# A fused decoder layer on eight cores: the last weight loads are issued only when earlier ones have landed

## The chip, the cores and the metric

The kernel runs as one program on the 8 NeuronCores of a Trainium2 chip. The metric is device time in microseconds (us) of the slowest core. There is no traffic between the cores in it: each computes the whole keys and values that it needs and the outputs of its own 64 tokens. Cores 0 to 3 lie on one die and 4 to 7 on the other.

## The reference, cut to what matters

One decoder layer in float32, for 512 tokens of width 2048 (attention and mLSTM branches side by side, a gated merge, cross-attention to 256 memory rows, a squared-ReLU MLP, a final norm):

```python
h = rms_norm(x, norm_mix);  z = h @ w_in
att = rms_norm(diff_attention(aq, ak, av, lam, slopes), attn_norm) * (1 - lam_init)
hm = rms_norm(mlstm(mq, mk, mv, mi + b_igate, mf + b_fgate), mlstm_norm) * sigmoid(mo)
y = sigmoid(ga) * (att @ w_attn_br) + sigmoid(gm) * (hm @ w_mlstm_br)
x = x + y @ w_out
x = x + cross_attention(rms_norm(x, norm_cross), rms_norm(mem, norm_mem)) @ w_co
x = x + square(relu(rms_norm(x, norm_mlp) @ w_up)) @ w_down      # 2048 -> 8192 -> 2048
return rms_norm(x, norm_final)
```

Nearly all bytes are weights. Every core reads every weight matrix once, and the product with `w_down` is the last large one.

## The kernel before

The host cuts all weights into 256 units of 1 MB, a float32 tile of 128 partitions by 2048 columns each, in the order in which they are used (`w_stream`). A planner (`PLAN`) writes the whole program order out by hand: a list of steps, each with the unit that it reads. TensorE walks through this list; VectorE and ScalarE walk through the same list and do what belongs to each step.

**The loads.** SyncE's queue issues every weight load, one after the other (loop over `u` at line 629; the load itself is line 687, and line 632 is its helper `load`). A unit goes into one of up to 23 slots of a ring in SBUF (`ring`). `PLAN.slots[u]` gives the slot, the unit or stage that must have freed it, and which use (turn) of the slot this is. Before a load SyncE waits for that slot's release, which TensorE signals when its last matmul on the unit is done (`unit_used`, or the bank's `full`). When a load has landed, its 16 DMA engines have each added 1 to the slot's semaphore `w_loaded[slot]`; TensorE waits for 16 times the turn (`loaded(u)`). Nothing but free slots limits how many loads are under way. The last unit, 255, is loaded in two halves of 512 KB, so that its first half can be used sooner.

**The end of the program.** Units 192 to 255 are `w_down`, in four column blocks: 192 to 223, 224 to 239, 240 to 247 and 248 to 255. For each unit TensorE does its matmuls of step `own` (line 770: the 64 tokens of `hid` against the unit, accumulated in `acc0` or `acc1`). After each block VectorE adds the residual (line 1681) and multiplies by the gain (line 1683), ScalarE squares the rows (line 1153) and TensorE sums them (`row_sum`, line 1031). The last step, `finish`, makes one factor per token from the sum (lines 1688, 1202, 1690), scales the second half of the rows (line 1693) and the first (line 1204), and two stores of 256 KB, one of them SyncE's (line 690), write the output.

Of the kernel before, what the change touches and what calls it, by code (L numbers as in the profile page):

```python
# [57 lines left out]
         "branches": 2, "x1": 1, "cmix": 1}  # L58
PASSING = {"x_sum0": (("own", "mbr", 1, 0),), "mweight1": (("own", "abr", 0, 0), ("own", "out", 1, 0)), "w_split": (("own", "abr", 1, 0),)}
SLOTS = EARLY + sum(LATER.values())  # L60
GROUP = 2
GROUPS = KD // GROUP
AHEAD = 3
# [62 lines left out]
class Plan:  # L126
# [10 lines left out]
    def ring(self):  # L137
# [16 lines left out]
        free = [(s, None) for s in range(EARLY)]  # L154
        turns, opened, until = [0] * SLOTS, EARLY, {}
        self.slots, self.opened = [], {}
# [93 lines left out]
    def keys(self, b, through):  # L250
# [3 lines left out]
        for u in range(2):  # L254
            unit = self.unit("w_in", 8 * u, 8, col, 256)
            for group in range(8 // GROUP):
                g = b * GROUPS + u * (8 // GROUP) + group
                self.split(min(g + AHEAD, (through + 1) * GROUPS - 1))
# [155 lines left out]
PLAN = Plan()  # L414
LAST_VALUES = ("values", KD - 1)
LAST_KEY = ("key", 5, 1, 8 // GROUP - 1)

# [13 lines left out]
def hybrid_layer(nc, w_stream, params, lam_rows, tables, x_own, x_all, x_rows, mem_all, out):  # L431
# [4 lines left out]
    def place(name, shape, where=None, dtype=F32):  # L436

        size = (int(np.prod(shape[1:])) * 4 + 31) // 32 * 32
        if where is None:
            where = cursor[0]  # L440
            cursor[0] += size
        return nc.alloc_sbuf_tensor_at(name, shape, dtype, offset=int(where))

    def region(size):
        start = cursor[0]
        cursor[0] += size
        return start
# [38 lines left out]
    r0 = region(8 * KB)  # L486
    w_hi = [place(f"w_hi{b}", [P, GROUP * 256], r0 + 2 * KB * b, F32R) for b in range(AHEAD + 1)]

# [58 lines left out]
    used = {n: sem(f"{n}_used") for n in bank}  # L547
    w_loaded = [sem(f"w_loaded{s}") for s in range(SLOTS)]
    unit_used = sem("unit_used")
# [44 lines left out]
    def down_tiles(ap, k):  # L594

        return ap.unsqueeze(1).broadcast_to([P, k, ap.shape[1]])

    key_units = [unit for step, numbers, _, unit in steps if step == "key"]

    def low_parts(g):  # L600

        slot, first = PLAN.slots[key_units[g]][0], g % (8 // GROUP) * GROUP * 256
        return slice(first, first + GROUP * 256), ring[slot], ring_low[slot]
# [22 lines left out]
    with nc.Block() as block:  # L626

        @block.sync
        def _(sp):

            def load(dst, src, done):
                sp.dma_start(dst, src).then_inc(done, 16)

            def load_x(c):
                load(x_raw[c][:].rearrange("p k t -> p (k t)"), x_all[c], x_loaded[c])

            for u in range(len(PLAN.units)):

                if u == 0:
                    load(vec[:], params, vec_loaded)  # L640
                    load_x(0)
                    load(ring[0][:], w_stream[0], w_loaded[0])
                    load_x(1)
                    load_x(2)
                    continue
                if u == 2:
                    load_x(3)
                    load(x_ext[:].rearrange("p k t -> p (k t)"), x_own, own_loaded)
                    load(dist[:], tables[:, 0:SEQ], tables_loaded)
                    load(masks[:], tables[:, SEQ:], tables_loaded)  # L650
                    load(lam_in[:].rearrange("p a d -> p (a d)"), lam_rows, lam_loaded)
                slot, freed, _ = PLAN.slots[u]
                if freed == "keys":

                    sp.wait_ge(full["key1"], at[LAST_KEY]["key1"] + 1)

                    for c in ((0, 1), (2,), (3,))[slot - PLAN.opened["keys"]]:
                        load(x_nat[c][:].rearrange("p t d -> p (t d)"), x_rows[c], nat_loaded[c])
                elif freed == "x_sum0":
                    sp.wait_ge(x_summed, 1)  # L660
                elif isinstance(freed, str) and freed.startswith("mix"):

                    f = int(freed[3:])
                    sp.wait_ge(full[f"aux{f % 2}"], at[("mix", f)][f"aux{f % 2}"] + 1)
                elif freed == "mweight1":

                    sp.wait_ge(used["aux1"], at[("mweight", 1)]["aux1"] + 1)
                elif freed == "w_split":
                    sp.wait_ge(used["aux1"], at[("weight", HEADS // 2 - 1)]["aux1"] + 1)
                elif freed == "branches":  # L670
                    sp.wait_ge(y_done, 2)
                elif freed == "x1":
                    sp.wait_ge(used["aux1"], at[("norm", "out")]["aux1"] + 1)
                elif freed == "cmix":
                    sp.wait_ge(full["key1"], at[("cmix",)]["key1"] + 1)
                elif freed == "memory":
                    sp.wait_ge(mem_ss_ready, 2)
                elif freed is not None:


                    name, count = PLAN.release[freed]
                    sp.wait_ge(unit_used if name is None else group_used if name == "group" else full[name], count)
                if u == len(PLAN.units) - 1:
                    load(ring[slot][:, 0:UNIT // 2], w_stream[u, :, 0:UNIT // 2], last_half)
                    load(ring[slot][:, UNIT // 2:], w_stream[u, :, UNIT // 2:], w_loaded[slot])
                    continue
                sp.dma_start(ring[slot][:], w_stream[u]).then_inc(w_loaded[slot], 16)  # L687

            sp.wait_ge(rows_scaled[1], 1)
            sp.dma_start(out[:, BLK:], g_rows[:, BLK:]).then_inc(out_stored, 16)  # L690
            sp.wait_ge(out_stored, 32)
# [10 lines left out]
        def _(pe):  # L702
# [7 lines left out]
            def loaded(u):  # L710
                slot, _, turn = PLAN.slots[u]
                pe.wait_ge(w_loaded[slot], 16 * turn)
# [24 lines left out]
            for step, numbers, banks, unit in steps:  # L737
# [9 lines left out]
                elif step == "own":  # L747

                    n, i = numbers
                    kind, _, _, _, nk, width = OWN[n]  # L750
                    acc = f"acc{n % 2}"
                    src, (ready, count) = inputs(kind, n)
# [1044 lines left out]
```

## Time and profile before

| | |
|---|---|
| median of 2 runs | 894.73 us (894.13 to 895.32) |
| the profiled execution's own time | 892.15 us |
| span of its slowest core, 2 | 890.3 us |
| spans of its cores 0 to 7 | 883.2, 889.1, 890.3, 885.9, 888.6, 883.1, 884.4, 890.3 us |
| mean granted TensorE clock of core 2 | 0.992 |
| busy on core 2 | PE 745.3 us (84%), DVE 191.7 us (22%), ACT 151.1 us (17%) |
| moved by DMA on core 2 | 281.65 MB, mean 316 GB/s |
| weight loads | 255 of 1024 KB and 2 of 512 KB, median 32.8 us from issue to landing (1024 KB) |

The page of the profile gives busy times by engine and, in 40 slices of the span, the busy share of each engine, the mean busy share of the 16 DMA engines and the bytes that they moved per second. The trace also answers for one stretch: which instruction started when and what it had waited for, how long loads took from issue to landing, and how busy the DMA engines were.

### The profile page before, as it was taken

What the parts mean: (1) busy time and instruction counts of PE and PEld (TensorE: products, weight loads), DVE (VectorE), ACT (ScalarE), POOL (GpSimd) and SP (SyncE); (2) the same over time, 40 slices, a digit from 0 to 9 for tenths busy, and PEclk for the clock granted to TensorE, in tenths of its full rate; (3) what the DMA queues carried; (4) which work ended last, traced back from release to release, by engine and by line L of the source; (5) the groups of instructions that cost most, each with busy time, mean ns of one, the idle gap of its engine ahead of it and who ended that gap; (6) DMA issues with size and microseconds to landing.
All of it is one profiled execution on the core that took longest, in us unless ns stands there. A gap on an engine that the chain in (4) does not pass through costs nothing.

```text
span 890.3 us, 9390 instructions; the slowest of 8 cores (883.1 to 890.3 us)
## 1 busy us (share of the span) xinstructions
PE 745.3 (84%) x4094; PEld 399.2 (45%) x4094; DVE 191.7 (22%) x337; ACT 151.1 (17%) x256; POOL 2.1 (0%) x7
## 2 busy tenths in 40 slices
PE   5999999999998999999999897666665866666565
PEld 3656553746375888346545432111111411123355
DVE  4766433242315222511011200000000000000000
ACT  6524302131213222440001100000000100000000
POOL 0000000000000000000000000000000000000000
PEclk9999999999999999999999999999999999999999
DMA  9974949997989999999999999999999999999995
GB/s 283 332 259 137 321 144 313 340 343 253 325 282 314 344 343 341 323 343 343 342 330 343 340 344 333 342 341 342 340 337 342 343 338 337 341 342 342 330 342 181
DMA packets 39496, 281.65 MB, mean 316 GB/s; under 512 B 4384, under 2 KB 4640, under 8 KB 5536
## 3 DMA queue, kind: packets, MB, share of 16 engines
q1 hardware_dynamic: 39024, 278.70, 92.7%
q10 hardware_dynamic: 432, 2.36, 0.9%
q8 instruction: 32, 0.52, 0.2%
q14 instruction: 8, 0.07, 0.0%
HBM read 280.51 MB, written 0.52 MB: 316 GB/s over the span
## 4 chain that ended last, share of the span: by engine, by line
PE 55%; DMA 41%; DVE 1%; SPq 1%; issue 1%; ACT 1%; DVEq 0%
DMA ring<-w_stream 41%; PE acc L770 18%; PE key L836 5%; PE key L837 5%; PE key L838 5%; PE fold L930 3%; PE key L980 3%; PE key L996 3%; PE acc L767 2%; PE aux L910 1%; PE aux L911 1%; PE aux L912 1%; PE fold L785 1%; PE key L910 1%; SPq L687 1%
## 5 line engine op out<-in xcount | busy, mean ns | idle before, releaser
L770 PE MATMUL acc<-ring,hid 128*64 128x128 f32 (+2 forms) x1024 | 126.6, 387 | 66.7 <-DMA ring<-w_stream 64.5
L770 PE MATMUL acc<-ring,normT 128*64 128x512 f32 (+1 forms) x576 | 127.8, 577 | 51.6 <-DMA ring<-w_stream 51.6
L770 PEld LDWEIGHTS acc<-ring,hid 128*64 128x64 f32 x1024 | 62.0, 137 | 125.7 <-DMA ring<-w_stream 91.8
L770 PEld LDWEIGHTS acc<-ring,normT 128*64 128x64 f32 x576 | 37.4, 136 | 136.8 <-DMA ring<-w_stream 78.4
L770 PE MATMUL acc<-ring,h_ext 128*64 128x512 f32 x384 | 87.1, 597 | 0.0
L836 PE MATMUL key<-xg_hi,w_hi 128*128 128x512 f32 x192 | 78.5, 409 | 6.0 <-DVE ring_low L1468 6.0
L837 PE MATMUL key<-xg_lo,w_hi 128*128 128x512 f32 x192 | 77.0, 401 | 0.0
L838 PE MATMUL key<-xg_hi,ring_low 128*128 128x512 f32 x192 | 76.1, 396 | 0.0
L1169 ACT ACTIVATE part<-acc 128x512 f32<-128x512 f32 (+1 forms) x17 | 9.9, 585 | 235.4 <-PE acc L770 235.4
L770 PEld LDWEIGHTS acc<-ring,h_ext 128*64 128x64 f32 x384 | 25.8, 136 | 52.9 <-issue 52.9
L836 PEld LDWEIGHTS key<-xg_hi,w_hi 128*128 128x128 f32 x192 | 36.7, 191 | 23.3 <-issue 9.0
L1681 DVE TENSOR_TENSOR y_rows<-acc,x_rows 128x128 f32<-128x128 f32 (+2 forms) x4 | 1.7, 425 | 191.1 <-PE acc L770 191.1
L1468 DVE TENSOR_TENSOR ring_low<-ring,w_hi 128x512 fp32r<-128x512 f32 x48 | 31.8, 688 | 46.6 <-ACT w_hi L1136 46.5
L1460 DVE TENSOR_TENSOR relu<-relu,rs_own 128x512 f32<-128x512 f32 x8 | 5.5, 693 | 166.8 <-ACT relu L1185 166.8
L838 PEld LDWEIGHTS key<-xg_hi,ring_low 128*128 128x128 f32 x192 | 36.9, 192 | 8.5
L837 PEld LDWEIGHTS key<-xg_lo,w_hi 128*128 128x128 f32 x192 | 36.8, 192 | 7.6 <-issue 0.2
L1136 ACT ACTIVATE w_hi<-ring 128x512 fp32r<-128x512 f32 x48 | 28.5, 623 | 50.3 <-PE key L838 39.5
L1153 ACT ACTIVATE sq<-y_rows 128x128 f32<-128x128 f32 (+2 forms) x4 | 1.7, 417 | 179.0 <-DVE y_rows L1681 179.0
L930 PE MATMUL fold<-ring,mixed 128*64 128x128 f32 (+1 forms) x384 | 30.9, 312 | 0.0
L980 PE MATMUL key<-memg,ring 128*128 128x256 f32 x128 | 28.6, 381 | 0.0
L770 PE MATMUL acc<-ring,yT 128*64 128x512 f32 x128 | 28.6, 596 | 0.0
L996 PE MATMUL key<-ring,memg 128*128 128x512 f32 x64 | 28.4, 597 | 0.0
(236 smaller groups left out, 664.8 us busy)
## 6 DMA issues: line engine op xcount, KB each, us to landing
ring<-w_stream SPq DMA_DIRECT2D x255, 1024.0 KB, 32.8
x_raw<-x_all SPq DMA_DIRECT2D x4, 1024.0 KB, 13.9
x_nat<-x_rows SPq DMA_DIRECT2D x4, 1024.0 KB, 15.3
memg<-mem_all ACTq DMA_DIRECT2D x2, 1024.0 KB, 15.7
ring<-w_stream SPq DMA_DIRECT2D x2, 512.0 KB, 28.8
x_ext<-x_own SPq DMA_DIRECT2D x1, 608.0 KB, 22.0
masks<-tables SPq DMA_DIRECT2D x1, 434.0 KB, 23.0
dist<-tables SPq DMA_DIRECT2D x1, 256.0 KB, 21.2
```

Source lines behind the costliest of these rows:

```text
L767: ins = nc.tensor.matmul(bank[acc][0:EXT, :], src[:, k, :], w, start=k == 0, stop=k == nk - 1)
L770: ins = nc.tensor.matmul(bank[acc][e * TOK:(e + 1) * TOK, 0:half], src[:, k, :], w[:, e * half:(e + 1) * half], start=k == 0, stop=k == nk ...
L836: nc.tensor.matmul(bank[f"key{m}"][:], hi, xg_hi[:, k, :], start=k == 0, stop=False)
L837: nc.tensor.matmul(bank[f"key{m}"][:], hi, xg_lo[:, k, :], start=False, stop=False)
L838: ins = nc.tensor.matmul(bank[f"key{m}"][:], lo, xg_hi[:, k, :], start=False, stop=k == KD - 1)
L910: nc.tensor.matmul(dst, x_hi, wT_hi[:, t, columns], start=t == 0, stop=False, skip_group_check=True)
L930: ins = nc.tensor.matmul(bank[name][e * TOK:(e + 1) * TOK, p * width:(p + 1) * width], mixed[k % 4][:, first + h, :], weights(unit)[:, at_ ...
L980: ins = nc.tensor.matmul(bank[f"key{m}"][:, 0:MEM], weights(unit)[:, j * 256 + m * P:j * 256 + (m + 1) * P], memg[:, k, :], start=k == 0, ...
L996: ins = nc.tensor.matmul(bank[f"key{m}"][:], memg[:, k, m * P:(m + 1) * P], weights(unit)[:, j * BLK:(j + 1) * BLK], start=k == 0, stop=k ...
L1136: nc.scalar.activation(w_hi[g % (AHEAD + 1)][:], raw[:, place_of], ACT.Copy).then_inc(split_hi, 1)
L1169: nc.scalar.activation(part[n % 2][0:rows, 0:cols], bank[acc][0:rows, 0:cols], ACT.Copy, scale=root).then_inc(used[acc], 1)
L1468: tt(low[:, place_of], raw[:, place_of], w_hi[g % (AHEAD + 1)][:].bitcast(F32), ALU.subtract).then_inc(split_lo, 1)
```

## The change

Three places in SyncE's order of loads are now tied to landings. For the last 40 units (216 to 255) SyncE, before it issues unit u, also waits until unit u-3 has landed whole, that is on all 16 DMA engines. For the last 10 (246 to 255) it also waits for unit u-2. The slot waits stay as they were. The order, the sizes and the slots of the loads and all work of the other engines are the same.

```diff
@@ -58,6 +58,7 @@
 SLOTS = EARLY + sum(LATER.values())
+IN_FLIGHT = ((40, 3), (10, 2))
 GROUP = 2
 GROUPS = KD // GROUP
 AHEAD = 3
@@ -680,6 +681,10 @@
                     name, count = PLAN.release[freed]
                     sp.wait_ge(unit_used if name is None else group_used if name == "group" else full[name], count)
+                for left, most in IN_FLIGHT:
+                    if len(PLAN.units) - u <= left:
+                        slot_before, _, turn = PLAN.slots[u - most]
+                        sp.wait_ge(w_loaded[slot_before], 16 * turn)
                 if u == len(PLAN.units) - 1:
                     load(ring[slot][:, 0:UNIT // 2], w_stream[u, :, 0:UNIT // 2], last_half)
                     load(ring[slot][:, UNIT // 2:], w_stream[u, :, UNIT // 2:], w_loaded[slot])
```

## Rows read from the trace of the kernel before

**Rows 1.** The page's 40 slices of core 2: DMA share in tenths, GB/s.
```profile
DMA  9974949997989999999999999999999999999995
GB/s 283 332 259 137 321 144 313 340 343 253 325 282 314 344 343 341 323 343 343 342 330 343 340 344 333 342 341 342 340 337 342 343 338 337 341 342 342 330 342 181
```

**Rows 2.** Spans by core; 2 and 7 are slowest, 3 neighbours 2.
```profile
core 2: 890.3 us, clock 0.992
core 3: 885.9 us, clock 0.991
...
core 7: 890.3 us, clock 0.993
```

**Rows 3.** The chain that ended last, shares of the span by line.
```profile
DMA ring<-w_stream 41%; PE acc L770 18%; PE key L836 5%; PE key L837 5%; PE key L838 5%; PE fold L930 3%; PE key L980 3%; PE key L996 3%; PE acc L767 2%; PE aux L910 1%; PE aux L911 1%; PE aux L912 1%; PE fold L785 1%; PE key L910 1%; SPq L687 1%
```

**Rows 4.** Loads issued from 731 to 856 us: count, size, median us to landing.
```profile
ring<-w_stream SPq DMA_DIRECT2D x39, 1024.0 KB, 34.1
```

**Rows 5.** SyncE's waits from 720 to 860 us: total, times, longest us.
```profile
SPq L687 <- PE acc L770: 67.0, 32, 8.1
```

**Rows 6.** TensorE in order of time: unit 216 (start, duration, idle before, releaser).
```profile
763.92 1.94 PE L770 MATMUL acc<-ring,hid 128*64 128x512 f32 x8 [1.20 <-DMA ring<-w_stream]
```

**Rows 7.** The same: units 246, 250, 253, then 254 and 255 together.
```profile
858.20 1.97 PE L770 MATMUL acc<-ring,hid 128*64 128x128 f32 x32 [1.50 <-DMA ring<-w_stream]
...
870.45 1.97 PE L770 MATMUL acc<-ring,hid 128*64 128x128 f32 x32 [1.06 <-DMA ring<-w_stream]
...
878.83 1.97 PE L770 MATMUL acc<-ring,hid 128*64 128x128 f32 x32 [0.49 <-DMA ring<-w_stream]
881.24 3.71 PE L770 MATMUL acc<-ring,hid 128*64 128x128 f32 x64 [0.44 <-DMA ring<-w_stream]
```

**Rows 8.** Stretches of core 2; last: clock, DMA share, GB/s.
```profile
764.00:858.00 94.00, 58.51 (x520) 31.83 (x520) 2.23 (x4) 1.23 (x4) 0.00 (x0) 1.00 1.00 339
...
870.00:875.00 5.00, 3.50 (x60) 3.26 (x62) 0.00 (x0) 0.00 (x0) 0.00 (x0) 1.00 0.97 307
875.00:880.00 5.00, 3.58 (x62) 3.09 (x60) 0.00 (x0) 0.00 (x0) 0.00 (x0) 1.00 0.59 239
880.00:885.00 5.00, 4.51 (x80) 4.02 (x75) 0.00 (x1) 0.00 (x0) 0.00 (x0) 1.00 0.07 29
```

**Rows 9.** The same stretches of core 3.
```profile
764.00:858.00 94.00, 59.77 (x568) 35.91 (x565) 2.23 (x4) 1.23 (x4) 0.00 (x0) 0.98 1.00 340
...
870.00:875.00 5.00, 2.73 (x46) 2.41 (x46) 0.00 (x0) 0.00 (x0) 0.00 (x0) 1.00 0.86 263
875.00:880.00 5.00, 4.54 (x84) 4.30 (x82) 0.00 (x0) 0.00 (x0) 0.00 (x0) 1.00 0.12 51
```

**Rows 10.** The two half loads of unit 255: issue duration, first, last; time to landing.
```profile
L632 SPq DMA_DIRECT2D ring<-w_stream x2: 2655/2656/2658, 853.0 to 855.7; - x2
...
DMA to landing us min/median/max: 28.1/28.8/29.5
```

**Rows 11.** In order of time: SyncE's output store (start, duration).
```profile
887.25 0.35 SPq L690 DMA_DIRECT2D out<-g_rows  x1
```

**Rows 12.** A load's issue at 81.17 us, with no other under way: start, duration.
```profile
81.17 0.33 SPq L687 DMA_DIRECT2D ring<-w_stream  x1
```

**Rows 13.** That load (stretch 81 to 82 us): median us to landing.
```profile
ring<-w_stream SPq DMA_DIRECT2D x1, 1024.0 KB, 4.7
```

**Rows 14.** Another with none under way (issued 216 to 217.5 us).
```profile
ring<-w_stream SPq DMA_DIRECT2D x1, 1024.0 KB, 6.2
```

**Rows 15.** The load behind it, one ahead (issued 218 to 219.5 us).
```profile
ring<-w_stream SPq DMA_DIRECT2D x1, 1024.0 KB, 8.2
```

**Rows 16.** Three loads of 221 to 227 us, two or three ahead of each.
```profile
ring<-w_stream SPq DMA_DIRECT2D x3, 1024.0 KB, 9.6
```

**Rows 17.** Core 2 from 227 to 240 us, columns as in rows 8.
```profile
227.00:240.00 13.00, 13.00 (x64) 4.54 (x62) 4.62 (x10) 3.90 (x6) 0.00 (x0) 1.00 1.00 328
```

## The prediction

> **What bounds the kernel now.** I read the spans first [rows 2]: cores 2 and 7 end together, core 3 ends 4.4 us earlier. Then the slices [rows 1]: from about 310 us on the DMA share is at 9 tenths or more in every slice but the last, at 323 to 344 GB/s. The chain that ended last [rows 3] is 41% weight loads, against 18% for the costliest matmul line. So in its second half the kernel runs at the rate at which weights arrive, and a change at the tail acts through the landing of the last load.
>
> How the loads run there: a load issued after 731 us lands 34.1 us later [rows 4]. A unit is 1.0486 MB, which at 339 GB/s [rows 8] is 3.09 us, so 34.1 / 3.09 = 11 loads are under way. SyncE waits for freed slots [rows 5] and is far ahead of the data. TensorE needs 1.94 us for a unit and then idles 1.20 us for the next landing [rows 6].
>
> The part to look at is the drain. Unit 255 was issued as two halves; the second, issued at 855.7 us, landed 28.1 us later, at 883.8 [rows 10]. But the DMA share fell long before: 0.97, then 0.59, then 0.07, which is about one engine of 16 [rows 8]. A load has landed only when its slowest engine is through, so the 16 engines are at different units: most are done near 875 us and one or a few work on to 883.8. The mean engine time left unused from 870 to 883.8 is 5 x 0.03 + 5 x 0.41 + (3.8 - 5 x 0.07) = 5.65 us. The lag also grows. From unit 216 at 763.92 us to unit 246 at 858.20 [rows 6, 7] the slowest engine took 94.28 / 30 = 3.143 us per unit; the mean over the engines is 3.09. And it is no fixed weakness of that engine: as the others finish, units come faster, 2.41 us from unit 253 to 254 [rows 7], and bytes per busy engine rise from 339 to 239 / 0.59 = 405 GB/s for the whole set. What the idle engines leave, the busy ones of this core and its neighbour take.
>
> **The change part by part.** Nothing is added but waits, on SyncE alone. Queued behind them are further weight loads and, after the last, the output store at 887.25 [rows 11], by when all loads have long landed. TensorE is reached only through landings. The issue itself costs 0.33 us where nothing blocks it [rows 12], against 3.09 us per unit.
>
> 1. *Slots.* Covered at no cost: with 3 loads under way a slot has been free for some 8 units when it is wanted. If this cover were gone it would be the 1.94 us of matmuls, still under 3.09.
>
> 2. *Going from 11 loads to 3, at unit 216.* The engines that lead run dry until unit 213 has landed on the slowest. I put this at about 3 us (a lead of 5 to 8 us is cut to two units less the time that a new load needs beyond its transfer: 6.18 - 2.1 = 4.1). That lead I infer from the shares in [rows 8]: 5.65 us on average over the slowest. The 2.1 us is 4.7 us for a lone load [rows 13] less 1.0486 MB at 405 GB/s, 2.59 us. The slowest engine is never without work, and goes at about 2.6 us per unit instead of 3.14 in these 3 us: it gains 3 x (1 - 2.6 / 3.14) = 0.5 us. The rest of the leaders' idle time is lost or goes to the neighbour.
>
> 3. *Units 216 to 245 with 3 under way.* The slowest engine no longer falls behind, as the others are held to its pace: 30 x (3.143 - 3.09) = 1.6 us gained.
>
> 4. *Going from 3 to 2, at unit 246.* As step 2, one unit less of lead: 0.5 us gained.
>
> 5. *The neighbour's pauses.* Core 3 is some microseconds ahead, so its two pauses fall elsewhere in time, and this core may run at up to 405 GB/s instead of 339 for 3 us in each: 2 x 3 x (1 - 339 / 405) = 1.0 us gained.
>
> 6. *The drain.* Before, the last 9 units and their landing took 883.8 - 858.2 = 25.6 us, fast because the other engines were done. Now all engines finish nearly together, so this bonus is mostly gone: 9 x 3.09 = 27.8, less what core 3 leaves when it ends 4.4 us earlier [rows 2], 4.4 x 0.16 = 0.7: 27.1. That is 1.5 us lost.
>
> 7. *TensorE's tail.* Before, it ended unit 255 at 881.24 + 3.71 = 884.95 [rows 7], 1.15 us after the landing, since units 254 and 255 came faster than it worked. With 1.5 us between half units it ends one half unit, 3.71 / 4 = 0.93 us, after the landing: 0.2 gained.
>
> 8. *Issuing late.* This is the cost that the trace does not show directly. With 2 under way, a new load must be back within two units' time, 6.18 us. A lone load took 4.7 us in a quiet stretch and 6.2 in a busy one [rows 13, 14]; one issued behind another took 8.2 [rows 15]. The lower bound is 0 (4.7 is under 6.18). The upper is 8.2 / 2 = 4.1 us per unit: 10 x 1.01 = 10.1 us. I take the row for a busy stretch with a wake of 0.1: (6.2 + 0.1) / 2 = 3.15, so 10 x 0.06 = 0.6 us lost. For 3 under way the nearest rows are 9.6 / 3 = 3.20 us per unit [rows 16], which is also 1.0486 MB at 328 GB/s [rows 17]; but there the DMA share is 1.00, so the engines were never without work, and the lower rate is not one of late issue. Bounds 0 and 30 x 0.11 = 3.3 us; I take 0.2.
>
> For step 8 there is a rule that speaks against the change. A lone load of this trace took 4.7 us at best [rows 13]. The Trainium skill, HBM Reference, Latency, puts an HBM access at 0.2 us on average and 2 us under high load; an estimate from it is 4.7 + 1.8 = 6.5 us for a lone load beside full traffic, 3.25 us per unit with two under way, and the last ten units would lose 1.6 us where the row of 6.2 us gives 0.6.
>
> Sum: -0.5 - 1.6 - 0.5 - 1.0 + 1.5 - 0.2 + 0.6 + 0.2 = -1.5 us, a span of 888.8 instead of 890.3. The profiled execution took 892.15 by its own time, 1.85 more than its span; the median of the runs is 894.73, 2.6 above that. The same difference on the median gives 893.2 us.
>
> **The rivals.**
>
> *The drain becomes full* (chance 0.14). If what the held engines leave always reaches the lagging ones, here or on the neighbour, nearly all of the 5.65 us comes back, less the 1 to 1.5 us of lead that two loads still allow: 4.2 to 4.7 us, about 890.3. For it speaks that the packets do go faster when others stop (405 against 339). Against it: 405 is only 1.19 times 339, so while most engines of both cores are held together, capacity is lost; at 870 to 875 us core 3 is at 0.86 and core 2 at 0.97 [rows 8, 9].
>
> *Two loads are too few* (0.22, the one that ends slower). At the issue of units 246 to 255 the engines run dry before the next load reaches them, and with a new slowest engine for each unit every unit costs its maximum. It decides from the point where a load's way from issue to landing exceeds two units' time, 6.18 us, by more than the gain of 2.3 us over ten units, that is at 6.6 us. Midway between 3.15 and 4.1 us per unit it costs 10 x 0.535 = 5.35 us, with half of the 3.3 us for three loads 7.0, less the gain of 2.3: +4.7, about 899.4. At both upper bounds 13.4 - 2.3 = 11.1, 905.8; even this is under 2% (17.9 us). The rows of 6.2 and 8.2 us speak for it, 4.7 and the share of 1.00 against.
>
> *The waits do nothing that counts* (0.18). The slowest engine keeps its own pace, the leaders only wait longer, and they come to the end with the rest of their lead gone: 894.2 to 895.2, about 894.7. Against it speaks that landings sped up to 2.41 us when others ended.
>
> *A small gain as summed* holds the remaining 0.46, from 891.7 to 894.2.
>
> **How the numbers follow.** The likeliest is 893.2 us; its own range is 891.7 to 894.2. To leave out no more than 2 in 10, the range takes in most of the full drain below (889.5) and most of the slower case above (899.0). About 2% is what a measurement of this kernel can tell from no change: 876.8 and 912.6 us. Below the first lies nothing that a rival gives, as 5.65 us is all that the drain holds; I leave 0.01. Above the second lies more than both upper bounds of step 8; I leave 0.02. Within 2%: 0.97.
>
> **What would show it right or wrong.** Steps 2 to 4: loads to landing near 9 us instead of 34.1 for units 216 to 245, near 6 for the last ten; the unit pace between TensorE's matmuls from 216 to 246 at 3.09 instead of 3.143; the DMA share a little under 1.00 with GB/s near 339. Step 6: the DMA share at 0.9 or more until some 2 us before the last landing, and no stretch at 0.07. Step 8 is wrong if the last ten units come at over 3.25 us each, or if GB/s falls under 320 in units 216 to 245. The whole is wrong if idle engines give nothing to the slowest.

## The result, and the profile after

The changed kernel is slower: 897.12 us (median of 30 runs) against 893.12 us of the kernel before on the same chips, a ratio of 1.0045 with a 95% interval of 1.0035 to 1.0055, or 4.0 us. A second comparison on another chip gave 1.0039 (1.0018 to 1.0061). Forecast were 893.2 against 894.73 us, a gain of 1.5 us. Chips differ by about 1% in this kernel, so only ratios to the kernel before on the same chip are compared below.

The profiled execution has a span of 892.7 us on core 7. The spans of the cores that are compared below:

```profile
core 2: 891.7 us, clock 0.987
...
core 5: 891.4 us, clock 0.990
...
core 7: 892.7 us, clock 0.986
```

The page's slices of core 7, to be read beside [rows 1], which are of core 2: the last three slices are 344, 294 and 202 GB/s where 330, 342 and 181 stood.

```profile
DMA  9973959997989999999999999999999999999995
GB/s 270 333 269 121 320 171 319 339 346 251 318 289 313 339 345 341 323 339 346 342 330 342 337 344 331 344 336 346 337 341 340 342 338 327 326 341 340 344 294 202
```

SyncE's waits on core 7 from 740 to 885 us have a new releaser. It used to wait for TensorE to free a slot [rows 5]; now it waits 40 times for a landing, the longest 23.9 us, while 11 loads drain to three (line 687 is the new wait; columns: total, times, longest us):

```profile
SPq L687 <- DMA ring<-w_stream: 133.9, 40, 23.9
```

So the change does what it says. The loads of 752 to 847 us and of 846 to 879 us on core 7, count, size and median us to landing (two answers; 34.1 before [rows 4]):

```profile
ring<-w_stream SPq DMA_DIRECT2D x30, 1024.0 KB, 9.2
...
ring<-w_stream SPq DMA_DIRECT2D x9, 1024.0 KB, 6.7
```

TensorE on core 2 in order of time, in the answers for 751 to 763.5 us and 844 to 890 us. The first row begins at unit 213 and holds three; then come unit 216, units 245 to 247, unit 254 and the two halves of 255. To be compared with [rows 6, 7], and with two rows of before that follow in the next fence, for units 213 and 245.

```profile
752.78 7.07 PE L775 MATMUL acc<-ring,hid 128*64 128x512 f32 x24 [2.15 <-DMA ring<-w_stream]
760.44 1.94 PE L775 MATMUL acc<-ring,hid 128*64 128x512 f32 x8 [0.60 <-DMA ring<-w_stream]
...
849.54 1.97 PE L775 MATMUL acc<-ring,hid 128*64 128x128 f32 x32 [0.48 <-DMA ring<-w_stream]
854.27 1.97 PE L775 MATMUL acc<-ring,hid 128*64 128x128 f32 x32 [2.77 <-DMA ring<-w_stream]
856.74 1.97 PE L775 MATMUL acc<-ring,hid 128*64 128x128 f32 x32 [0.51 <-DMA ring<-w_stream]
...
881.70 1.97 PE L775 MATMUL acc<-ring,hid 128*64 128x128 f32 x32 [0.93 <-DMA ring<-w_stream]
883.94 1.09 PE L775 MATMUL acc<-ring,hid 128*64 128x128 f32 x16 [0.27 <-DMA ring<-w_stream]
885.19 1.09 PE L775 MATMUL acc<-ring,hid 128*64 128x128 f32 x16 [0.16 <-DMA ring<-w_stream]
```

```profile
754.67 1.94 PE L770 MATMUL acc<-ring,hid 128*64 128x512 f32 x8 [0.92 <-DMA ring<-w_stream]
...
854.74 1.97 PE L770 MATMUL acc<-ring,hid 128*64 128x128 f32 x32 [0.53 <-DMA ring<-w_stream]
```

From these rows, on core 2:

| stretch | before, us | after, us | difference |
|---|---|---|---|
| unit 213 to 216 (loads drain from 11 to 3) | 9.25 | 7.66 | -1.6 |
| unit 216 to 245 (three under way) | 90.82, 3.132 per unit | 89.10, 3.072 per unit | -1.7 |
| unit 245 to 254 (two under way) | 26.50, 2.94 per unit | 32.16, 3.57 per unit | +5.7 |
| unit 254 to TensorE's end of unit 255 | 3.71 | 4.58 | +0.9 |

The sum is +3.2 us. (The profiled execution had reached unit 213 1.9 us sooner, so its core 2 ends only 1.4 us later.) The first half of the change gains 3.3 us and the second loses 6.5. How large the first row is depends on the unit that it starts from, since unit 213 came late after the change: from unit 212 (751.81 us before, 748.69 after) to 216 the gain is 0.4 us and not 1.6. The landings of all eight cores give 1.0 us on average from unit 212 to 216. The pause itself is short on core 2: the mean share of the 16 engines fell to 0.92 and 0.80 for 2 us each, which is 0.6 us of idle time.

```profile
752.00:754.00 2.00, 1.22 (x4) 0.43 (x6) 0.00 (x0) 0.00 (x0) 0.00 (x0) 0.81 0.92 258
754.00:756.00 2.00, 2.00 (x8) 0.62 (x6) 0.00 (x0) 0.00 (x0) 0.00 (x0) 0.50 0.80 279
```

Stretches of core 2 (columns as in [rows 8]) show the second half's loss: with three under way 336 GB/s, with two 302 at a DMA share of 0.93.

```profile
764.00:849.00 85.00, 55.19 (x478) 31.05 (x474) 2.23 (x4) 1.23 (x4) 0.00 (x0) 0.98 0.98 336
849.00:882.00 33.00, 19.70 (x300) 17.52 (x300) 0.58 (x2) 0.40 (x2) 0.00 (x0) 0.95 0.93 302
```

One thing more differs: TensorE's clock. On core 5 the last 64 matmuls (units 254 and 255) took 5.38 us, where core 2 of before took 3.71 [rows 7], and the granted clock from 880 to 886 us was 0.72 of full speed, a mixture of its two levels of 2.4 and 1.2 GHz, after a wait of 4.26 us for data (TensorE in order of time, then the stretch):

```profile
880.48 5.38 PE L775 MATMUL acc<-ring,hid 128*64 128x128 f32 x64 [4.26 <-DMA ring<-w_stream]
```

```profile
880.00:886.00 6.00, 5.38 (x64) 5.14 (x64) 0.09 (x1) 0.00 (x0) 0.00 (x0) 0.72 0.18 73
```

All four cores of this die, 4 to 7, took 5.14 to 5.38 us for these 64 matmuls, and core 7, the slowest core of the execution, is one of them. The same matmuls of core 7 before and after:

```profile
881.17 3.71 PE L770 MATMUL acc<-ring,hid 128*64 128x128 f32 x64 [0.50 <-DMA ring<-w_stream]
```

```profile
882.08 5.14 PE L775 MATMUL acc<-ring,hid 128*64 128x128 f32 x64 [2.59 <-DMA ring<-w_stream]
```

They begin 0.9 us later and end 2.3 us later, so 1.4 of the 2.4 us by which core 7's span grew lie in the lower clock. The next slowest core, 2, ends 1.0 us before core 7 without this loss, so the clock can have cost this execution 1.0 us at most.

### The profile page after: what moved, and what is told of

Its sections match the earlier page's. It is cut to its first block, busy times and chain, and to the rows that moved or that the text cites. A ratio compares the mean times of both kernels' runs of the same rounds, so it can differ in the third digit from the quotient of the medians.

```text
span 892.7 us, 9430 instructions; the slowest of 8 cores (883.7 to 892.7 us)
## 1 busy us (share of the span) xinstructions
PE 749.5 (84%) x4094; PEld 403.9 (45%) x4094; DVE 191.7 (21%) x337; ACT 151.1 (17%) x256; POOL 2.1 (0%) x7
## 4 chain that ended last, share of the span: by engine, by line
PE 55%; DMA 41%; SPq 1%; DVE 1%; issue 1%; ACT 0%; DVEq 0%
DMA ring<-w_stream 41%; PE acc L775 19%; PE key L841 5%; PE key L842 5%; PE key L843 5%; PE fold L935 3%; PE key L985 3%; PE key L1001 3%; PE acc L772 2%; SPq L692 1%; PE aux L916 1%; PE aux L915 1%; PE aux L917 1%; PE fold L790 1%; PE key L915 1%; PE aux L887 1%
## 5 line engine op out<-in xcount | busy, mean ns | idle before, releaser
L775 PE MATMUL acc<-ring,hid 128*64 128x128 f32 (+2 forms) x1024 | 131.5, 401 | 66.8 <-DMA ring<-w_stream 64.6
L775 PEld LDWEIGHTS acc<-ring,hid 128*64 128x64 f32 x1024 | 67.1, 145 | 126.5 <-DMA ring<-w_stream 93.9
```

What stands on the lines that cost most here:

```text
L775: ins = nc.tensor.matmul(bank[acc][e * TOK:(e + 1) * TOK, 0:half], src[:, k, :], w[:, e * half:(e + 1) * half], start=k == 0, stop=k == nk ...
```

## The experiments

The theory (A): two loads are too few to keep the rate up, every unit pays for it, and three are enough. The rivals: (B) a hold costs once, in the pause in which nothing is issued, whatever number it then allows; (C) TensorE's lower clock in the long waits is a part of the loss; (D) three loads cost per unit too. Later A was split: A1, a lone load's way is longer than two units' time; A2, two are too few because the refill comes late, in steps of a whole unit; A3, 2 MB under way are too little in any step.

**Three for the last 40 units.**

```diff
-IN_FLIGHT = ((40, 3), (10, 2))
+IN_FLIGHT = ((40, 3),)
```

> Only the first half of the change: units 216 to 255 each wait for unit u-3, and none waits for u-2. Theory A (two loads are too few, three are enough): the gain of the changed kernel up to unit 245 stays and the loss after it is gone, so this is faster than before by 1 to 3 us (ratio 0.9965 to 0.999), loads land about 9.2 us after issue to the end, and the last ten units come at 3.0 to 3.1 us each. Theory B (holding loads back costs in itself, above all the pause in which no load is issued): slower than before by 1 to 3 us, nearly as the changed kernel (ratio 1.001 to 1.003). Theory C (TensorE's clock falls in the long waits for data and its tail grows): no gain and no loss from the clock here, since waits are as short as before.

Measured: ratio 0.9989 (0.9970 to 1.0009). The step from 2 to 3 at the end takes the whole loss away, against B. Whether a gain is left was open, so it was timed again, with this expectation:

> Three under way for the last 40 units once more. Theory A: faster than before by 1 to 3 us, ratio 0.9965 to 0.999, less than three for 120, since the engines have 30 units instead of 110 in which they are held level. If nothing is gained by a hold of 40 units: 0.9995 to 1.001.

Measured: 0.9996 (0.9972 to 1.0021). A gain of the 1 to 3 us that A expected is not shown by either. In the two profiles the stretch of 770 to 880 us has a DMA share of 1.00 at 332 GB/s (core 0 of the first) and 331 (core 2 of the second), against 339 before on another chip [rows 8]. The first shows core 0:

```profile
770.00:880.00 110.00, 68.50 (x708) 42.06 (x708) 2.82 (x6) 1.63 (x6) 0.00 (x0) 1.00 1.00 332
```

The next run, two for the last 10, was made on the same chip as the first and has no hold before unit 246. From 765 to 845 us its eight cores moved 335 to 338 GB/s, and those of this run 329 to 333 (core 0 of each, the run with three for 40 second):

```profile
765.00:845.00 80.00, 49.37 (x418) 26.26 (x418) 2.23 (x4) 1.24 (x4) 0.00 (x0) 1.00 1.00 337
```

```profile
765.00:845.00 80.00, 50.23 (x364) 23.38 (x360) 2.23 (x4) 1.23 (x4) 0.00 (x0) 1.00 1.00 329
```

So three loads may cost about 1% of the rate while they hold, as D has it. A third run on this chip with the same hold there, the one with extra matmuls below, moved 328 to 337 GB/s, so the size of this cost is open.

**Two for the last 10 units.**

```diff
-IN_FLIGHT = ((40, 3), (10, 2))
+IN_FLIGHT = ((10, 2),)
```

> Only the second half of the change: units 246 to 255 wait for unit u-2, nothing is held before. Theory A: the last nine steps take about 3.57 us each instead of 2.94, and the gain of units 216 to 245 is missing, so slower than before by 5 to 8 us (ratio 1.006 to 1.009), more than the changed kernel. Theory B: one pause, a longer one (from 11 loads to 2): slower by 2 to 4 us, no more than the changed kernel. Theory C: the clock drops in some cores' last units as in the changed kernel, 1 to 2 us of the loss.

Measured: 1.0067 (1.0051 to 1.0083), 6 us slower, more than the changed kernel, as A expected and B did not. The last ten units hold the loss. That the changed kernel loses less because its first thirty held units gain fits this and is not shown: the two intervals, 1.0051 to 1.0083 and 1.0035 to 1.0055, meet.

**Two for all of the last 40.**

```diff
-IN_FLIGHT = ((40, 3), (10, 2))
+IN_FLIGHT = ((40, 2),)
```

> The wait for unit u-2 on all of the last 40 units. Theory A: the loss is one per unit, 3.5 to 3.6 us each instead of 3.14, so 40 units cost 13 to 18 us against before (ratio 1.015 to 1.02). Theory B: the loss is one of the pause, and the number of units does not matter: within 2 us of the changed kernel (ratio 1.002 to 1.007).

Measured: 1.0163 (1.0143 to 1.0183), about 14.7 us. Against two for 10 that is 30 units more for 8.6 us more. The loss grows with the number of units, so B falls. TensorE's lower clock in the last two units can't be the main cause either: it is paid once, and was 1.4 to 1.7 us (5.14 and 5.38 against 3.71). On core 2 the engines moved 298 GB/s, 3.52 us per unit, although their share is 0.96; 34 loads of core 4 took a median of 7.0 us to land:

```profile
770.00:890.00 120.00, 73.47 (x700) 45.97 (x700) 2.81 (x6) 1.63 (x6) 0.00 (x0) 0.93 0.96 298
```

```profile
ring<-w_stream SPq DMA_DIRECT2D x34, 1024.0 KB, 7.0
```

**Three for the last 10 units.**

```diff
-IN_FLIGHT = ((40, 3), (10, 2))
+IN_FLIGHT = ((10, 3),)
```

> The wait for unit u-3 on the last 10 units alone. Theory A: one pause and no loss per unit, little gain since only ten units are held level: ratio 0.999 to 1.001. Theory B (the pause costs): 1 to 3 us slower, as the run with two for the last ten was slower: ratio 1.001 to 1.004. Against the run with two for the last ten (ratio 1.0067) this changes one number, so that the difference is what the third load is worth.

Measured: 1.0002 (0.9978 to 1.0025): no change. Beside two for 10 (1.0067, on another chip) the third load is worth about 0.65% or 6 us over ten units, and the pause by itself costs nothing that can be measured.

**One for the last 10 units.**

```diff
-IN_FLIGHT = ((40, 3), (10, 2))
+IN_FLIGHT = ((10, 1),)
```

> One load under way for the last ten units, each issued when the one in front has landed: the pace per unit is then the time of a lone load from issue to landing, all cores loading the same way. Theory A1 (two are too few because the way of a lone load is longer than two units' time of 6.2 us at the full rate): 6.2 us or more per unit, ratio 1.03 or more. Theory A2 (a lone load comes back in 4.7 to 5.5 us, less than 6.2, and two are too few because of the differences between the 16 engines and between loads, each unit waiting for its slowest): 4.8 to 5.6 us per unit, ratio 1.018 to 1.026.

Measured: 1.0247 (1.0212 to 1.0282), 22 us. Nine loads of core 7 took a median of 4.9 us from issue to landing, and the engines moved 193 GB/s, 5.43 us per unit:

```profile
ring<-w_stream SPq DMA_DIRECT2D x9, 1024.0 KB, 4.9
```

```profile
856.00:900.00 44.00, 24.82 (x292) 22.19 (x292) 0.58 (x2) 0.40 (x2) 0.00 (x0) 0.73 0.56 193
```

A lone load is back well within two units' time of 6.18 us, also when all cores load alike, so A1 falls. But the load on HBM is less here too; what a load's way is under full traffic this run does not tell.

**Two units' worth in halves.** Each of the last ten units is loaded as two halves of 512 KB, and a half is issued when the half four places in front has landed; TensorE waits for both.

```diff
-IN_FLIGHT = ((40, 3), (10, 2))
+IN_FLIGHT = ((40, 3),)
+HALVED = 10
...
+                if u >= len(PLAN.units) - HALVED:
+                    slot_before, _, turn = PLAN.slots[u - 2]
+                    if u - 2 in halves:
+                        sp.wait_ge(halves[u - 2], 16)
+                    else:
+                        sp.wait_ge(w_loaded[slot_before], 16 * turn)
+                    load(ring[slot][:, 0:UNIT // 2], w_stream[u, :, 0:UNIT // 2], halves[u])
+                    sp.wait_ge(w_loaded[slot_before], 16 * turn)
+                    load(ring[slot][:, UNIT // 2:], w_stream[u, :, UNIT // 2:], w_loaded[slot])
```

> As the changed kernel, two units' worth under way at the end and three before, but each of the last ten units is loaded as two halves of 512 KB, and a half is issued when the half four places in front has landed. Theory A2 (what costs is the late refill in steps of a whole unit): 3.1 to 3.3 us per unit instead of 3.57, ratio 0.999 to 1.002. Theory A3 (2 MB under way are too little whatever the step): 3.5 us or more per unit, ratio 1.004 or more.

Measured: 1.0036 (1.0014 to 1.0059), where the changed kernel has 1.0045 and 1.0039. The ratio lies between what A2 and A3 expected and its interval reaches into both, but the profile decides against A2: 296 GB/s from 850 to 880 us on core 5, 3.54 us per unit, no faster than with whole units (the landings of all eight cores give 3.61 us per unit on average, and 3.62 in the changed kernel); 15 half loads took 7.2 us to land.

```profile
850.00:880.00 30.00, 17.30 (x260) 15.77 (x260) 0.58 (x2) 0.40 (x2) 0.00 (x0) 0.94 0.96 296
```

```profile
ring<-w_stream SPq DMA_DIRECT2D x15, 512.0 KB, 7.2
```

A step of half the size refills sooner and changes nothing measurable: this speaks for A3, the amount under way. In both versions a load is issued only when an earlier one has landed on the slowest of the 16 engines, so what this wait costs beside the amount is not separated.

**Extra matmuls in TensorE's waits.** The changed kernel with work that holds TensorE's clock; the results of the extra matmuls are not read.

```diff
+FILL = 6
...
+                    if len(PLAN.units) - 11 <= unit < len(PLAN.units) - 2:
+                        if unit == len(PLAN.units) - 11:
+                            pe.wait_ge(used["fold0"], PLAN.turns["fold0"] + 1)
+                        for _ in range(FILL):
+                            nc.tensor.matmul(bank["fold0"][:, 0:P], ident[:], ident[:], start=True, stop=True)
```

> The changed kernel with six extra matmuls of 128x128 into a bank that is no longer used, after each of units 245 to 253, some 0.9 us of work that fills TensorE's wait for the next unit. Loads and waits are those of the changed kernel. Theory C: the granted clock stays at 1.00 in the tail on all cores, the last 64 matmuls take 3.7 us on every core and not 5.1 to 5.5 on some, and the time is 1 to 2 us below the changed kernel (ratio to before 1.0025 to 1.0035). Theory A without C: the time is that of the changed kernel (ratio 1.004 to 1.005), since the loss is all in the landings.

Measured: 1.0046 (1.0030 to 1.0062). Timed again beside the changed kernel itself:

> The changed kernel once more, beside its version with extra matmuls. Ratio to before 1.0035 to 1.0055, as first measured.

> The changed kernel with six extra 128x128 matmuls after each of units 245 to 253. If TensorE's lower clock in the tail is part of the loss (theory C), this is 1 to 2 us faster than the changed kernel beside it (ratio between the two 0.998 to 0.999). If not, the two agree within 0.5 us, although the last 64 matmuls take 3.7 us or, as two groups of 32 and two of 16, no longer than before on every core.

Measured: 1.0039 (1.0018 to 1.0061) for the changed kernel, 1.0041 (1.0020 to 1.0062) with the extra matmuls. On the slowest core of the changed kernel, core 3, the last 64 matmuls took 5.38 us; on the slowest core with the extra matmuls, core 0, the last 16 took 1.09, as at full speed:

```profile
890.25 5.38 PE L775 MATMUL acc<-ring,hid 128*64 128x128 f32 x64 [2.82 <-DMA ring<-w_stream]
```

```profile
891.99 1.60 PE L783 MATMUL fold<-masks 128*128 128x128 f32 x12
893.52 3.02 PE L776 MATMUL acc<-ring,hid 128*64 128x128 f32 x48
896.73 1.09 PE L776 MATMUL acc<-ring,hid 128*64 128x128 f32 x16 [0.18 <-DMA ring<-w_stream]
```

The clock was held there and the time did not fall, so the timing gives C no support. The test is a weak one, though: the intervals reach 2 us to each side, and the six matmuls took 1.60 us, not the 0.9 planned, so that TensorE was busy for 3.43 us with each unit and had hardly a wait left. C is therefore not ruled out as a small part: the rows of core 7 above put at most 1.0 us of the changed kernel's loss in that execution on the clock. The larger part is in the landings.

**A longer hold: three for the last 120 units.**

```diff
-IN_FLIGHT = ((40, 3), (10, 2))
+IN_FLIGHT = ((120, 3),)
```

> The wait for unit u-3 on the last 120 units and no wait for u-2: three times the length of the run with three for 40. If three loads are enough (theory A), the cost per unit is nothing and the slow engines are held level from unit 136 on: the same as three for 40 or up to 3 us less, 1 to 4 us below before (ratio 0.9955 to 0.999). If three loads cost 0.05 us per unit or more (theory D: with few loads under way every unit waits for its slowest engine), 120 units cost 6 us or more: ratio 1.004 or more.

Measured: 0.9958 (0.9940 to 0.9977). Once more, on another chip:

> Three for the last 120 units once more, beside the run with halves and the one with four. Theory A (three cost nothing per unit, and hold the engines level from unit 136 on): ratio 0.994 to 0.998, beyond its interval. If the first result (0.9958) was the chip's or its hour's: 0.999 to 1.001.

Measured: 0.9977 (0.9961 to 0.9994). Both times faster than before beyond the interval, by 3.8 and 2.0 us. This is the version that beats both kernels. D falls as a net cost: 120 units with three loads cost nothing in sum. In the first profile, core 2 moved 337 GB/s from 764 to 858 us, its loads took 9.2 us, and the drain is short: the share is 0.99 from 875 to 880 us, where it was 0.59 in the profile before [rows 8], on another chip. Where the gain comes from can be seen beside the runs with three, four and one load for the last units, made on the same chip and not held before unit 216 or 246: from the landing of unit 130 to that of 205 they took 235.3 to 236.5 us (mean of eight cores), and with the hold from unit 136 on 232.6. From 205 to 245 the hold gains nothing (124.1 against 123.3 to 123.9). So the landings come sooner already by unit 205, long before the drain.

```profile
764.00:858.00 94.00, 59.02 (x528) 32.36 (x530) 2.23 (x4) 1.23 (x4) 0.00 (x0) 1.00 1.00 337
...
870.00:875.00 5.00, 3.94 (x64) 3.45 (x64) 0.00 (x0) 0.00 (x0) 0.00 (x0) 1.00 1.02 360
875.00:880.00 5.00, 2.62 (x44) 2.38 (x46) 0.00 (x0) 0.00 (x0) 0.00 (x0) 1.00 0.99 325
```

**Four under way,** for 40 and for 120 units.

```diff
-IN_FLIGHT = ((40, 3), (10, 2))
+IN_FLIGHT = ((40, 4),)        # and in another run ((120, 4),)
```

> Four loads under way for the last 40 units. Theory A: no loss, and less of the gain than with three, since engines may be one more unit apart: ratio 0.998 to 1.000. Theory D: the loss of three is smaller with four, so if three for 40 gained less than it could, four gains more: ratio 0.996 to 0.998.

> Four under way for the last 120 units. If the gain of three for 120 comes from engines being held level, four allow a spread of one unit more, 5 to 6 us instead of 2 to 3 at the end, and gain 1 to 2 us less: ratio 0.997 to 0.9985. If it comes from something else that a long hold does: ratio 0.995 to 0.9965, as much as three.

Measured: 0.9982 (0.9955 to 1.0009) for 40 units, 0.9983 (0.9969 to 0.9998) for 120. Four for 120 gain 1.5 us, as expected from a looser hold, but three for 120 on the same chip gained 2.0, and the intervals overlap: that the gain comes from the level of the engines is likely and not shown.

A run with three for the last 170 units, and the first ones with halves, with four for 120 and with three for 120 again, gave no usable comparison, as the kernel before itself took 925.8 us on that chip; all but the first were run again as above.

## Why the prediction was wrong

It forecast a small gain and gave the rival "two loads are too few" 0.22; that rival is what happened, at its place and with a smaller price than its 899.4 us. Applied to the median that the prediction started from, the ratio gives 894.73 x 1.0045 = 898.8 us, on the other side of 894.73 than forecast.

- *Steps 2 and 5, the pause and the neighbour's.* Right in sign, open in size. Step 2 gave 0.5 us. Core 2 gained 1.6 us from unit 213 to 216 and 0.4 from unit 212; the mean of eight cores from unit 212 is 1.0. The pause was shorter than the 3 us of the working: 0.6 us of mean idle time on core 2. No run tells step 5 from step 2.
- *Step 3, no falling behind.* Not shown. On core 2 3.132 us per unit became 3.072, 1.7 us, for 1.6 forecast, but that is one profile of one chip. On the chip of the first run with three for 40 it is the other way: 3.145 us per unit with the hold and 3.082 in the run with two for 10, which has none there (means of eight cores). The timings, 0.9989 and 0.9996, do not show that a gain reaches the end either, while three for 120 do gain.
- *Step 6, the drain's bonus.* Right on core 2: at 3.09 us per unit, nine units take 27.8 us; before they took 26.5, so 1.3 us were to lose; the whole of this step was put at 1.5. The three runs with three for 40 or for 10, in which three loads may be under way to the end, took 27.6 to 28.8 us for these nine units (means of eight cores).
- *Step 8, issuing late, is the one that failed, a term of the sum that was mis-sized.* It was put at 0.6 us for ten units, 3.15 us per unit, from the load of 6.2 us that had been issued with none under way [rows 14]. Measured were 3.57 us per unit: 32.16 - 27.8 = 4.4 us on nine units or 0.48 each, eight times the 0.06 of the term: for ten units 4.8 us in place of 0.6, which alone turns the forecast gain into a loss. The row chosen was for a lone load. With two under way every load has another in front of it, and its median way was 6.7 to 7.0 us, half of which is 3.35 to 3.5. The row for that case was at hand, 8.2 us [rows 15], and stood only for the upper bound; taken as it stands it would have given 4.1 us per unit, 0.53 too much where 3.15 was 0.42 too little. The rival's price took the middle of the two, 3.62, and that is near what was measured. The point from which the rival was to decide, 6.6 us from issue to landing, was right: 6.7 and 7.0 are over it. For three loads the 9.2 us measured are 3.07 per unit, where 9.6 and 3.20 had been read from [rows 16].
- *Step 4* can't be told from step 8 in the rows.
- *Step 7, TensorE's tail.* Forecast as 0.2 us gained. On core 2 the last half took 1.09 us from its start, behind a wait for its landing, so the tail neither grew nor shrank by much; on the slowest core, 7, the clock fell and the last 64 matmuls took 1.4 us more. The step kept the full clock through the longer waits and gave no reason for it. It is the second miss: at most 1.0 us of the slowest core's time, by the profile, and no timing shows it apart.

The Trainium skill, HBM Reference, Latency, gives 0.2 us on average and 2 us under high load, and the estimate made from it was 6.5 us for a lone load beside full traffic, 3.25 us per unit, a loss of 1.6 us. The trace before agrees with its direction: a lone load took 4.7 us in a quiet stretch and 6.2 in a busy one [rows 13, 14]. The estimate was nearer than mine and still under the 3.57 us measured.

## What to carry to other kernels

A bound on loads under way is a bound on the rate: take the issue-to-landing time of a load that has as many loads in front of it as the bound allows, under the full traffic of all cores, and divide by the bound. Here three loads of 1 MB are at the edge and two are under it; cutting the last ten into halves did not help. A hold that is loose enough can pay a little near the end of a long stream, where the DMA engines have drifted apart: three loads for the last 120 units gained 3.8 and 2.0 us, while a gain for the last 40 is not shown. And a wait that grows can cost more than itself: look at TensorE's granted clock on the slowest core as well.

## What the runs showed of the hardware

The rate against the amount under way, all eight cores loading: 1 MB 193 GB/s per core (4.9 us to landing), 2 MB 298 to 302 (7.0 us), 3 MB 328 to 340 (9.2 us), 11 MB 335 to 339 (34.1 us [rows 4, 8]). Unexpected was that with 2 MB the engines count as busy for 0.93 to 0.96 of the time and yet move 11 to 12% less (302 and 298 against 339): 4 to 7% of the time is idle, and the transfers themselves take longer, as the bytes for each busy engine show (302 / 0.93 = 325 and 298 / 0.96 = 310 GB/s for the whole set, against 339). So the DMA share alone does not show the loss, and GB/s has to be read with it. With one load under way it is idle time alone: the share fell to 0.56, and 193 / 0.56 = 345. And in the trace TensorE's clock fell in or after waits for data: before the last 64 matmuls these were 2.59 us on core 7 and 4.26 on core 5. The length of the one wait does not decide it: on core 2 unit 246 took 1.97 us as at full clock behind a wait of 2.77 us, and three units behind one of 2.15 us took 7.07 us, at a granted clock of 0.50 from 754 to 756 us.
